# Sums of weight blocks for a seven-product matrix multiplication: made by chained accumulating DMA in DRAM instead of on GpSimd and VectorE

## The edit

The four sums of both layers are made in DRAM, by DMAs that GpSimd issues, for all 17 blocks at once in four column chunks of 544 columns: per layer 32 DMAs, of 512 rows of 2176 bytes each (1.1 MB), 16 that copy and 16 that add into what the destination holds. Each waits for the one before. Layer 0's are spread over the first output projection (0 to 15), its first-half up-projection (16 to 26, one every two blocks) and down-projection (27 to 31); layer 1's over layer 0's second down-projection (0 to 15) and the K and V projections (16 to 31). GpSimd's additions, the copies of the upper gate blocks, the stores of S1 and S3 and VectorE's additions are gone; all four sums are loaded, 128 columns of 512 rows at a time, in place of two sums and two gate blocks. Two small copies of convolution states per paired block go from ScalarE to VectorE.

```diff
@@ -78,7 +78,7 @@
...
-    s_dram = nc.dram_tensor("weight_sums_kept", (NG, P, 2, HK, P), F32).ap()
+    s_dram = nc.dram_tensor("weight_sums", (2, 4, HK * P, NG * P), F32).ap()
...
@@ -343,8 +341,7 @@
...
-        sx_t, sx_h, sx_l, SX_T, SX_H, SX_L = l_t, l_sq, l_m, 16, 8, 2
-        sg_a, sg_s, sg_u, s_out, SG_A, SG_S, SG_U, S_OUT = x_sp, st_pe, x_rt, [ld_v, ld_s], 3, 3, 4, (192, 48)
+        sx_t, sx_h, sx_l, SX_T, SX_H, SX_L, sums_made = l_t, l_sq, l_m, 16, 8, 2, s_np
...
@@ -962,6 +959,9 @@
...
+            for i in range(2 * KB):
+                pool.wait_ge(w_used, first["out00"] + i + 3)
+                weight_sum(pool, 0, i)
...
@@ -1611,10 +1605,6 @@
         def parts_kept(sp, layer, t):
             g, q = divmod(t - first[f"up{layer}0"] - 2 * FS0, 2)
             for low, high, x, signal in ((0, w_hi, whi[t % RING], hi_out), (1, w_lo, wlo[t % RAWS], lo_out)):
-                if low and q == 1:
-                    f = FS0 + g
-                    sp.wait_ge(sg_s, SG_S + 2 * (NG * layer + g + 1))
-                    sp.dma_start(s_dram[g].rearrange("p a k m -> p (a k) m"), S13[f % 2]).then_inc(s_out[f % 2], 16)
                 sp.wait_ge(high, t + 1 + 2 * low)
                 if q == 0:
                     sp.dma_start(w_dram[g, 0:2, :, low].rearrange("a p k m -> p a k m"), x[:].bitcast(F32).rearrange("p (a k) m -> p a k m", a=2)).then_inc(signal[0], 16)
@@ -1624,8 +1614,7 @@
         def paired_sp(sp, layer, g):
             f, s = FS0 + g, g % 2
             if g == 0:
-                for j in range(2):
-                    sp.wait_ge(s_out[j], sums_count(layer, FS1 - 2 + (FS1 - j) % 2))
+                sp.wait_ge(sums_made, 16 * SUMS * (layer + 1))
                 sp.wait_ge(kept_out, rows_kept(layer))
                 sp.wait_ge(sx_t, SX_T + 4 * (layer + 1))
                 for q in range(2):
@@ -1642,8 +1631,7 @@
...
                 if item in range(4):
-                    src = s_dram[g, :, item // 2] if item % 2 == 0 else cols(A["ffn_w_gate"][layer], f, HK * (item // 2), HK)
-                    sp.dma_start(S_raw[item][s], src).then_inc(s_ld[item][s], 16)
+                    sp.dma_start(S_raw[item][s], cols(s_dram[layer, item], g, 0, HK)).then_inc(s_ld[item][s], 16)
...
@@ -1734,10 +1722,7 @@
 
         def weight_high(act, layer, g, item):
             n = ITEMS.index(item)
-            if item in ("S2", "S4"):
-                act.wait_ge(sg_u, SG_U + u_count(layer, g, item))
-            else:
-                act.wait_ge(s_ld[n][g % 2], S_LD + landed(layer, g))
+            act.wait_ge(s_ld[n][g % 2], S_LD + landed(layer, g))
             if g >= 1:
                 if item == "S4":
                     act.wait_ge(w_used, used_count(layer, g - 1, "P3"))
@@ -1745,41 +1730,9 @@
                     act.wait_ge(sg_p, SG_P + p_count(layer, g - 1, ("P5", "P6", "P7")[n]))
             nc.scalar.copy(S_high[n], S_raw[n][g % 2]).then_inc(sg_h, 1)
 
-        def weight_sum(dve, layer, g, item):
-
-            n = ITEMS.index(item)
-            dve.wait_ge(s_ld[n][g % 2], S_LD + landed(layer, g))
-            if item == "S2":
-                dve.wait_ge(s_ld[0][g % 2], S_LD + landed(layer, g))
-                other = S_raw[0][g % 2]
-            else:
-                dve.wait_ge(sg_u, SG_U + u_count(layer, g, "S2"))
-                other = S_raw[1][g % 2]
-            nc.vector.tensor_tensor(S_raw[n][g % 2], other, S_raw[n][g % 2], ALU.add).then_inc(sg_u, 1)
-
-        def first_half_sums(pool, layer, f):
-
-            t = first[f"up{layer}0"] + 2 * f + 1
-            x = raw[t % RAWS]
-            pool.wait_ge(w_raw[t % RAWS], 16 * (t // RAWS + 1))
-            if f >= FS0 + 2:
-                pool.wait_ge(s_out[f % 2], sums_count(layer, f - 2))
-            pool.wait_ge(sg_a, SG_A + NG * layer + f - FS0 + 1)
-            nc.gpsimd.tensor_tensor(S13[f % 2][:, 0:HK], x[:, 0:HK], x[:, HK:KB], ALU.add).then_inc(sg_s, 1)
-            nc.gpsimd.tensor_tensor(S13[f % 2][:, HK:KB], A11_kept[f % 2], x[:, 0:HK], ALU.add).then_inc(sg_s, 1)
-
-        def first_half_copy(act, layer, f):
-
-            t = first[f"up{layer}0"] + 2 * f
-            if f >= FS0 + 2:
-                act.wait_ge(sg_s, SG_S + 2 * (NG * layer + f - 2 - FS0 + 1))
-            nc.scalar.copy(A11_kept[f % 2], raw[t % RAWS][:, 0:HK]).then_inc(sg_a, 1)
-
         def weight_low(dve, layer, g, item):
             n = ITEMS.index(item)
             dve.wait_ge(sg_h, SG_H + part_count(layer, g, item))
-            if item in ("S1", "S2"):
-                dve.wait_ge(sg_u, SG_U + u_count(layer, g, "S2" if item == "S1" else "S4"))
             nc.vector.tensor_tensor(S_low[n][g % 2], S_raw[n][g % 2], S_high[n].bitcast(F32), ALU.subtract).then_inc(sg_d, 1)
 
         def samples_in(g):
@@ -1797,8 +1750,6 @@
...
-            nc.scalar.copy(fstg[:, f, 0:2], gp[:, HP1:HP1 + 2])
-            nc.scalar.copy(fstg[:, f, 2:18].rearrange("p (b s) -> p b s", b=DB), samples_in(gp)[:, :, 4:6])
...
@@ -1974,7 +1923,7 @@
                             then(nc.vector.scalar_tensor_tensor(out=d, in0=win(j), scalar=tap, in1=s_, op0=ALU.mult, op1=ALU.add))
                 if half == 0:
                     then(nc.vector.tensor_copy(gtail[:, f, :], g[:, n:n + 2]))
-                elif begin == 0:
+                else:
                     then(nc.vector.tensor_copy(fstg[:, f, 0:2], g[:, HP1:HP1 + 2]))
                     then(nc.vector.tensor_copy(fstg[:, f, 2:18].rearrange("p (b s) -> p b s", b=DB), gs[:, :, 4:6]))
                 own()
@@ -2030,7 +1979,6 @@
...
-                    weight_sum(dve, layer, g + 1, "S2")
...
@@ -2088,11 +2035,8 @@
...
                 if half == 1 and f == FS0 - 1:
-                    weight_sum(dve, layer, 0, "S2")
...
-                    if half == 0 and FS0 <= f + 1 < FS1:
-                        dve.wait_ge(sg_a, SG_A + NG * layer + f + 1 - FS0 + 1)
...
@@ -2259,6 +2200,11 @@
                 for n in range(KB):
                     read_by_act(pool, uses[f"down{layer}{half}"] + n)
                     pool.dma_start(m_dram[n][:, 0:WID[half]], m_out[n % 2][:, 0:WID[half]]).then_inc(m_st[n % 2], 16)
+                    if half == 0 and layer == 0 and n < 5:
+                        weight_sum(pool, 0, 27 + n)
+                    if half == 1:
+                        weight_sum(pool, 1, 2 * n)
+                        weight_sum(pool, 1, 2 * n + 1)
 
         def parts_back_pool(pool, layer, half, k, ring):
 
@@ -2268,6 +2214,22 @@
             pool.wait_ge(m_st[k % 2], 16 * (s // 2 + 1))
             pool.dma_start(ring[k % 2][:, 0:WID[half]], m_dram[k][:, 0:WID[half]]).then_inc(m_ld[k % 2], 16)
 
+        def weight_sum(pool, layer, i):
+
+            gate, value = A["ffn_w_gate"][layer], A["ffn_w_up"][layer]
+            S1, S2, S3, S4 = (s_dram[layer, n] for n in range(4))
+            step, at_ = i // 4, CHUNK * (i % 4)
+            dst, src, row, add = ((S1, value, 0, False), (S3, gate, 0, False), (S1, value, HK, True), (S3, value, 0, True),
+                                  (S2, S1, 0, False), (S2, gate, 0, True), (S4, S2, 0, False), (S4, gate, HK, True))[step]
+            c0 = at_ + (FS0 * P if src is gate or src is value else 0)
+            to, of = dst[:, at_:at_ + CHUNK], src[row * P:row * P + HK * P, c0:c0 + CHUNK]
+            if SUMS * layer + i >= 1:
+                pool.wait_ge(sums_made, 16 * (SUMS * layer + i))
+            if add:
+                pool.dma_start(to, of, accum_op=ALU.add).then_inc(sums_made, 16)
+            else:
+                pool.dma_start(to, of).then_inc(sums_made, 16)
+
         def product_stored(pool, layer, f):
             pool.wait_ge(f_lo, FB * (2 * layer + 1) + f + 1)
             if f >= 1:
@@ -2276,8 +2238,10 @@
 
         def up_pool(pool, layer, half):
             if half == 0:
-                for f in range(FS0, FS1):
-                    first_half_sums(pool, layer, f)
+                for f in range(FB):
+                    if layer == 0 and f % 2 == 1:
+                        pool.wait_ge(w_used, first["up00"] + 2 * f + 3)
+                        weight_sum(pool, 0, 16 + f // 2)
             if half == 1:
                 pool.wait_ge(n_lo, KB * (X_FFN[layer] + 2))
                 for k in range(2):
@@ -2440,6 +2404,8 @@
                     pool.dma_start(k_dram[n][:, tokens(half)], kbuf[i % 2][:, 0:WID[half]]).then_inc(k_st[i % 2], 16)
                 if i >= 1:
                     turn_pool(pool, i - 1)
+                if n % 2 == 0:
+                    weight_sum(pool, 1, 16 + KB * half + n // 2)
                 if half == 1 and 1 <= n <= KB:
                     pool.dma_start(h_dram[:, n - 1, :], hT[:, n - 1, :]).then_inc(h_kept, 16)
 
```

More of the change, by code:

```diff
@@ L285, in yoco_step @@
     S_raw, S_low = zip(*(zip(in_h(n), unit((wide, wide_r), 2 * RAWS + n)) for n in range(4)))
-    A11_kept = [unit((extra,), j)[0] for j in range(2)]
-    S13 = [extra[:, (2 + 2 * j) * HK:(4 + 2 * j) * HK, :] for j in range(2)]
```

(8 more changed lines are left out.)

## The program it belongs to

```python
def conv_ffn(x, prev, w_gate, w_up, w_dw, w_down):
    g = x @ w_gate
    g_ext = jnp.concatenate([prev.astype(g.dtype), g], axis=1)
    g_c = depthwise_causal_conv(g_ext, w_dw)
    y = (jax.nn.gelu(g_c, approximate=True) * (x @ w_up)) @ w_down
    return y, g_ext[:, -(FFN_CONV_WIDTH - 1):]
```

## Where the time went without the edit

| what | value |
|---|---|
| time, median of 3 runs | 3046.2 us (3043.98 to 3050.08) |
| profiled execution: its time, its span | 3043.98 us, 3042.3 us |
| TensorE busy | 2974.9 us, 98% of the span |
| VectorE, ScalarE, GpSimd busy | 1981.8, 1458.4, 545.7 us (65%, 48%, 18%) |
| packets of the software DMA queue (GpSimd's) | 22784, 74.29 MB, 7.1% of 16 engines' span |
| packets of the hardware DMA queue (the sync engine's) | 490102, 607.70 MB, 58.1% |

### Profiler output for the unedited kernel

The page is one execution under the profiler, slowest core; times in us unless marked ns, Lnnn a source line. Parts: engine busy times, 40 slices in busy tenths (PEclk is TensorE's granted clock), DMA queues, the critical chain, the costliest instruction groups (busy, mean ns, idle before and its releaser), DMA issues.

```text
span 3042.3 us, 62953 instructions
## 1 busy us (share of the span) xinstructions
PE 2974.9 (98%) x24274; PEld 2580.2 (85%) x24274; DVE 1981.8 (65%) x2838; ACT 1458.4 (48%) x2811; POOL 545.7 (18%) x734
## 2 busy tenths in 40 slices
PE   8999999999999999999999999999999999999998
PEld 7987888888999998998777777777798888899898
DVE  6998688844787345534666666666568963677522
ACT  5344643333455233323676777777544333455422
POOL 0112012300000002220433333433102220000100
PEclk9999999999999999999999999999999999999999
DMA  4232258833786435556999999999637873487632
GB/s 132 73 85 79 84 186 284 299 115 120 238 277 216 150 106 182 176 164 211 345 388 403 395 405 392 406 403 395 233 88 259 290 233 113 147 293 254 207 110 84
DMA packets 513274, 686.19 MB, mean 226 GB/s; under 512 B 28705, under 2 KB 372122, under 8 KB 512904
## 3 DMA queue, kind: packets, MB, share of 16 engines
q1 hardware_dynamic: 490102, 607.70, 58.1%
q0 software_dynamic: 22784, 74.29, 7.1%
q10 hardware_dynamic: 92, 0.19, 0.0%
HBM read 553.68 MB, written 118.56 MB: 221 GB/s over the span
## 4 chain that ended last, share of the span: by engine, by line
PE 77%; DVE 10%; DMA 6%; issue 3%; ACT 3%; SPq 0%; DVEq 0%; POOL 0%; ACTq 0%; POOLq 0%
PE PS L1189 42%; PE PS L1655 9%; PE PS L2797 7%; PE PS L2833 4%; PE PS L2809 4%; DVE mT L992 4%; PE PS L2852 2%; PE PS L2871 2%; PE PS L2862 2%; DMA raw<-in_ffn_w_up 2%; DMA hT<-in_ffn_w_gate 2%; DVE wlo L420 1%; ACT whi L415 1%; PE PS L709 1%; DMA wide<-in_ffn_w_gate 1%
## 5 line engine op out<-in xcount | busy, mean ns | idle before, releaser
L420 DVE TENSOR_TENSOR wlo<-raw,whi 128x1024 fp32r<-128x1024 f32 (+1 forms) x300 | 359.3, 1198 | 579.9 <-ACT whi L415 561.1
L415 ACT CAST whi<-raw 128x1024 fp32r<-128x1024 f32 (+1 forms) x298 | 305.6, 1026 | 696.5 <-PE PS L1189 597.1
L1189 PE MATMUL PS<-xfh,whi 128*128 128x512 f32 (+3 forms) x1152 | 397.3, 368 | 19.6 <-DVE wlo L420 18.4
L1189 PE MATMUL PS<-xfh,wlo 128*128 128x512 f32 (+3 forms) x1152 | 392.0, 363 | 0.0
L1189 PE MATMUL PS<-xfl,whi 128*128 128x512 f32 (+3 forms) x1152 | 391.7, 363 | 0.0
L2797 PE MATMUL PS<-ident,kr 128*128 128x128 f32 x2048 | 277.2, 276 | 2.7 <-ACT kt L2967 2.6
L1189 PEld LDWEIGHTS PS<-xfh,whi 128*128 128x128 f32 x1152 | 208.8, 190 | 58.4 <-issue 23.9
L2797 PEld LDWEIGHTS PS<-ident,kr 128*128 128x128 f32 x2048 | 224.8, 141 | 39.1 <-issue 37.3
L3060 DVE COPY kt<-PS 128x512 f32<-128x512 f32 x256 | 172.4, 680 | 129.7 <-PE PS L2797 127.9
L1189 PEld LDWEIGHTS PS<-xfh,wlo 128*128 128x128 f32 x1152 | 208.5, 190 | 33.1
L1189 PEld LDWEIGHTS PS<-xfl,whi 128*128 128x128 f32 x1152 | 208.9, 190 | 31.7 <-issue 0.5
(11 more groups left out here) (448 smaller groups left out, 6903.2 us busy)
## 6 DMA issues: line engine op xcount, KB each, us to landing
kr<-in_cache_k SPq DMA_DIRECT2D x256, 512.0 KB, 7.7
vr<-in_cache_v SPq DMA_DIRECT2D x256, 512.0 KB, 7.4
raw<-in_ffn_w_down SPq DMA_DIRECT2D x64, 512.0 KB, 4.1
raw<-in_ffn_w_gate SPq DMA_DIRECT2D x54, 512.0 KB, 4.3
raw<-in_ffn_w_up SPq DMA_DIRECT2D x54, 512.0 KB, 4.2
extra_low<-weight_parts_kept SPq DMA_DIRECT2D x54, 512.0 KB, 5.4
wide_low<-weight_parts_kept SPq DMA_DIRECT2D x48, 512.0 KB, 5.0
weight_parts_kept<-whi SPq DMA_DIRECT2D x34, 512.0 KB, 4.4
```

What stands on the lines that cost most here:

```text
L415: nc.scalar.copy(whi[b][:, 0:blocks_of(t), :], raw[t % RAWS][:, 0:blocks_of(t), :]).then_inc(w_hi, 1)
L420: nc.vector.tensor_tensor(wlo[t % RAWS][:, 0:n, :], raw[t % RAWS][:, 0:n, :], whi[b][:, 0:n, :].bitcast(F32), ALU.subtract).then_inc(w_lo, 1)
L1189: mm = nc.tensor.matmul(PS[:, s + c, 0:c1 - c0], stationary(wt, t, kw + k), x(k0 + k)[:, c0:c1], start=start and k == 0 and wt is whi and ...
```

## A guess before measuring

TensorE was taken to bound the kernel wherever the change acts; 3046.2 - 9 (seven-product stretches) + 1.5 (added DMAs and shorter rows) = 3038.7, said as 3038.5 us, range 3028 to 3054.

## On the chip

Change in run time: +1.4%.

The changed kernel takes 3089.72 us (median of 4 runs, 3086.59 to 3092.24) beside 3048.07 us for the kernel before (4 runs, 3043.98 to 3050.08): ratio 1.0138, 95% interval 1.012 to 1.0155, slower by some 42 us. The profiled execution has a span of 3086.3 us beside 3042.3.

A forecast was written before the change was run, and what follows sets the result against it.

The forecast's parts named there:

- The DMAs and the shorter rows cost 1.5 us in all: Added cost: 64 chained DRAM copies, half accumulating, plus shorter S1 and S3 rows, charged 1.5 us for both.
- the other stages it called lightly used: Where most of the 64 copies sit: DMA lightly used there, unlike the first-half up-projection at a share of 0.81.
- The worst is that eleven bursts in the first up-projection cost 2 us each: Strongest way to slower: accumulating bursts delay weight loads, 22 us against a gain of 9, 3059 us; slower given 0.15.
- 9 us off in both seven-product stretches together: Gain in both seven-product stretches: VectorE stops waiting early for S2, so ScalarE's copies delay TensorE less; 9 us off.
- bounded the relief by TensorE's idle time: Up-projection and both seven-product stretches: relief can give back at most TensorE's idle 0.5 + 6.5 + 5.2 = 12.2 us.
- The named mechanism: Seven-product stretches: S2's addition waits for its load (8.4 us in 6 waits), delaying ScalarE's copies for TensorE (5.7 us).
- the 68 additions of 689 ns: VectorE's removed 36 + 32 additions; VectorE is busy 149 of 195 us, so their length alone does not count.
- Idle in the first up-projection is only 0.5 us: First-half up-projection: TensorE busy 204.48 of 205 us, so only 0.5 us of idle could be given back there.
- The shorter rows of S1 and S3: Loads of S1 and S3 take 5.1 instead of 4.4 us, but are fetched early enough; within the 1.5 us charge.

## Review

### Why the prediction was wrong

**The main cause.** The kernel is 42 us slower since 64 DMAs of 1.1 MB in DRAM, 32 of them accumulating, take 64.8 us out of it by their traffic, against a gain of about 21 us. With the DMAs cut to a few bytes, and nothing else of their order changed, the kernel took 3024.9 us instead of 3089.7. With the accumulations made plain copies of the same size it took 3043.8 us: 45.9 us of the 64.8 belong to accumulation. In the trace an accumulation of 1088 KB took 6.7 us of all 16 DMA engines, a copy 3.4 us, and a weight tile that met an accumulation landed in 10 to 12 us instead of 4.4. From 533 to 537 us, beside such an accumulation, 253 of its packets (186 ns each) and 231 of the sync engine's stores (98 ns each) started: the stores advanced packet for packet with it, and the tile load stood behind them in the sync engine's queue.

**"The DMAs and the shorter rows cost 1.5 us in all": the step that failed.** The prediction took the free part of the DMA share (0.81 busy in the first up-projection; the other stages it called lightly used, and K and V stood at 0.57) as room that could be filled almost for nothing, and it never priced one of the new DMAs. It should have set their engine time beside the slack of the next tile, which lasts 5.5 us on TensorE and is loaded in 4.2 us. The runs bound what fits: a copy of 3.4 us of all engines cost nothing in the first up-projection, an accumulation of 6.7 us cost about 3 us each time. The term was 64.8 us, some forty times what was charged.

**"The worst is that eleven bursts in the first up-projection cost 2 us each": right in kind, wrong in size and place.** Only four of the eleven accumulate, and the seven copies cost nothing: with every accumulation made a copy the stage took 241.5 us, as with the small DMAs, instead of 258.6. Of these 17 us, set against the small DMAs block by block, the four cost 12, about 3 us each. The other 5 come from an accumulation of the output projection that was issued late, at 420.7 us, inside this stage. All of it was less than a third of the loss. The stages that the prediction passed over as lightly loaded lost more: K and V 32 us, the first down-projection 8.6 us.

**GpSimd's order of work was not looked at.** The prediction named the chain of the DMAs but not that GpSimd also issues the stores and read-backs of those stages. In the last half of the second down-projection two accumulations of 9 to 12 us follow each block of about 17 us, and GpSimd falls behind. ScalarE then waited 16.9 us for the store of the last output block, which was issued late and took 12.2 us to land (2.3 before the change), and TensorE idled 9.5 us for it; the late store of the first K block cost TensorE another 5.5 us. With the K and V stage's own sums cut small its first half still took 117.3 us (96.3 before the change, 118.5 after); with those of the down-projection cut small it took 105.5. The backlog needs slow DMAs, and dropping the chain does not cure it: when every DMA was issued without waiting, each into its own destination, the kernel took 3106.2 us, 16 us more, and the loss moved into the down-projection (160.2 us instead of 138.0), where a weight tile beside two accumulations took 14.1 us to land.

**"9 us off in both seven-product stretches together": right in direction, too small.** They gained 7.4 and 6.3 us, 13.7 together. That the relief comes through TensorE's stalls, by way of VectorE's wait for a load, was right; it was the size that was off, and in part the means. The prediction bounded the relief by TensorE's idle time, but the busy time fell too: from 182.76 of 189 us at a granted clock of 0.99 to 179.78 of 182 us at 1.00 in layer 0. With the stalls, the slower matmuls behind them went away. The named mechanism, VectorE's wait for the load of S2 ahead of its other work, is half of it: with the 64 DMAs cut to a few bytes and the wait alone put back, the stretches took 186.2 and 185.6 us, beside 182.8 and 182.9 without it and 189.7 and 188.7 before the change. Part of the rest may be the 68 additions of 689 ns, which the prediction said would not count by their length; that was only argued and not tried.

**"Idle in the first up-projection is only 0.5 us": too small.** Layer 1's, which got no DMAs, fell from 243.5 to 241.5 us, and layer 0's went to 241.5 from 244.0 with small ones. The bound came from the stretch from 395 to 600 us, while the stage runs from 388 to 632 us, where TensorE was busy 241.84 of 244 us. Most of the difference, 1.8 us, lies behind 603.6 us, where one tile load took 9.9 us.

**The shorter rows of S1 and S3 cost nothing that shows**, as was forecast: a load of sums went from 4.4 to 5.2 us (median), and in the seven-product stretch of layer 0 ScalarE waited for such loads 3 times, 2.8 us in all, and TensorE not once.

The Trainium skill, in DMA: Bandwidth & Descriptors, section Queues, rings and completion order, says that each DMA engine takes turns between the queues that have work, a whole packet at a time. The trace agrees, by the counts of its own packets: 253 packets of the accumulation and 231 of the sync queue started from 533 to 537 us, 181 and 182 from 558 to 561 us. With turns by packet and not by time, the queue with the longer packets takes more of the engines (186 against 98 ns here).

### What to carry to other kernels

Before moving arithmetic into accumulating DMAs, price one of them in time of all DMA engines and set it beside the slack of the next transfer that the bottleneck waits for; here one took twice the time of a copy of the same size, and the mean DMA share of a stage said nothing about whether it would fit. Look also at what stands ahead of that transfer in its own queue, since the tile loads here were held by the stores before them. Count also what else the issuing engine has to issue in that stage: a chained DMA that takes longer than its slot delays every store behind it, and dropping the chain does not help where the transfers themselves are too much. And when an engine makes a sum off the critical path, look at where it waits for its input: here that wait alone, without the sum, was worth half of what was gained in the seven-product stretches.

### What the hardware showed that was not expected

- An accumulating DMA in DRAM went in 512 packets of 2176 bytes at a median of 187 ns, a plain one of the same size in 256 packets of 4352 bytes at 168 ns: 6.7 against 3.4 us of 16 engines. GpSimd was busy 1.0 to 1.25 us with the issue of one and 0.63 to 0.66 us with that of the other.
- Beside an accumulation, packets of the sync queue started about one for one with its own: 231 of 98 ns and 253 of 186 ns from 533 to 537 us.
- The granted clock of TensorE followed the stalls of the kernel after, in the first half of K and V (from:to, length, busy us and instructions of TensorE's matmuls, its weight loads, VectorE, ScalarE and GpSimd, then the granted clock, the DMA share and GB/s; the share is a sum of packet times and can pass 1):

```profile
1206.00:1212.00 6.00, 0.50 (x3) 0.26 (x2) 1.51 (x2) 0.96 (x2) 2.50 (x4) 0.80 1.09 324
1212.00:1216.00 4.00, 4.00 (x12) 3.30 (x12) 1.23 (x1) 1.11 (x2) 1.30 (x2) 0.50 1.07 391
1216.00:1220.00 4.00, 4.00 (x18) 3.20 (x17) 1.15 (x2) 0.60 (x1) 0.65 (x1) 0.95 1.02 382
```

After 5.5 us in which it stood idle, TensorE worked 4 us at 0.50, the lower of its two levels (1.2 and 2.4 GHz), and then the clock rose again; 12 matmuls took as long as 18 behind them. Over the whole kernel the same 24274 matmuls were busy 2984.7 us instead of 2974.9, at a mean granted clock of 0.988 instead of 0.995. So 10 of the 42 us, net of what the seven-product stretches gave back, are matmuls that ran slower and not waits.
